# A hybrid encoder block on eight cores: waits of VectorE, ScalarE and GpSimd carried by the operations

**Profiler page.** One profiled execution on the slowest core, in us unless ns is written; L12 is line 12 of the kernel. 1 busy time (PEld: TensorE's weight loads), 2 busy tenths in 40 slices (PEclk: granted clock), 3 DMA queues, 4 the chain that ended last, 5 costly groups with the idle time before them and its releaser, 6 DMA issues.

```text
span 1066.5 us, 21120 instructions; the slowest of 8 cores (1037.2 to 1066.5 us)
## 1 busy us (share of the span) xinstructions
PE 761.5 (71%) x6726; PEld 458.2 (43%) x6726; DVE 425.7 (40%) x940; ACT 548.5 (51%) x916; POOL 378.3 (35%) x538
## 2 busy tenths in 40 slices
PE   0877786877988999989989868811375673576563
PEld 0444442322454566655556433411354452454442
DVE  4677764676033355544445324742121111121111
ACT  3677774555386899987779524420132221232221
POOL 3345454333165443433333000064333242233412
PEclk9999985888997999997889988865588887888876
DMA  8699988665899996799796499780279999999976
GB/s 191 151 166 153 140 98 119 106 109 92 118 114 110 108 102 103 133 141 107 111 119 98 131 337 342 247 161 28 71 178 257 245 248 257 257 240 263 253 184 97
DMA packets 57686, 172.89 MB, mean 162 GB/s; under 512 B 11301, under 2 KB 11813, under 8 KB 57045
## 3 DMA queue, kind: packets, MB, share of 16 engines
q0 software_dynamic: 27040, 88.73, 55.0%
q1 hardware_dynamic: 27657, 74.93, 24.4%
q10 hardware_dynamic: 2880, 7.87, 2.3%
HBM read 195.12 MB, written 85.31 MB: 263 GB/s over the span
## 4 chain that ended last, share of the span: by engine, by line
PE 31%; SPq 17%; ACT 12%; DVE 12%; issue 12%; DMA 11%; another core or an unknown queue 1%; POOL 1%; DVEq 1%; ACTq 0%; POOLq 0%
SPq L1196 16%; PE pb L992 8%; ACT pbuf L1035 7%; PE pb L1008 4%; DMA wsl<-w_bf 3%; DMA X<-x 3%; PE pb L700 2%; PE pb L1240 2%; DMA hs<-h_rows,LT 2%; PE pb L1545 2%; PE pb L680 1%; DMA out<-X 1%; DMA hq<-h_rows,LQ 1%; PE pb L685 1%
## 5 line engine op out<-in xcount | busy, mean ns | idle before, releaser
L1035 ACT ACTIVATE pbuf<-pb 128x1024 bf16<-128x1024 f32 x256 | 255.2, 1023 | 43.3 <-PE pb L992 37.4
L992 PE MATMUL pb<-qhT,khT 96*128 96x512 bf16 x512 | 167.7, 411 | 7.6 <-ACT pbuf L1035 5.1
L1008 PEld LDWEIGHTS pb<-vo,pbuf 128*128 128x128 bf16 x2048 | 104.3, 102 | 81.0 <-issue 29.1
L1594 ACT ACTIVATE xT<-pb 128x1024 bf16<-128x1024 bf16 x32 | 32.8, 1024 | 187.1 <-PE pb L1522 127.6
L1008 PE MATMUL pb<-vo,pbuf 128*128 128x65 bf16 x2048 | 112.0, 199 | 8.5 <-issue 7.6
L1462 POOL DMA_INDIRECT out<-yb,LT x32 | 50.8, 1586 | 174.2 <-DVE yb L1639 84.5
L1545 PE MATMUL pb<-xT,wsl 128*128 128x160 bf16 x1024 | 99.9, 262 | 12.5 <-DMA wsl<-w_bf 11.9
L318 POOL DMA_DIRECT2D w_bf<-w_exp x96 | 52.5, 549 | 138.2 <-PE pb L992 94.7
L1545 PEld LDWEIGHTS pb<-xT,wsl 128*128 128x128 bf16 x1024 | 90.8, 112 | 24.3 <-issue 19.3
L1639 DVE TENSOR_SCALAR yb<-pb,LT 128x512 f32<-128x512 f32 x32 | 24.0, 751 | 156.9 <-PE pb L1556 151.2
L1226 POOL DMA_INDIRECT lists<-ent,posA x32 | 32.1, 1003 | 121.0 <-DVE posA L1430 112.2
(11 more groups left out here) (235 smaller groups left out, 1461.6 us busy)
## 6 DMA issues: line engine op xcount, KB each, us to landing
w_bf<-w_exp POOLq DMA_DIRECT2D x96, 512.0 KB, 9.4
wsl<-w_bf SPq DMA_DIRECT2D x108, 384.0 KB
xt<-x SPq DMA_DIRECT2D x16, 512.0 KB, 10.9
X<-x SPq DMA_DIRECT2D x16, 512.0 KB, 5.9
out<-X SPq DMA_DIRECT2D x16, 512.0 KB, 9.3
wsl<-w_bf ACTq DMA_DIRECT2D x20, 384.0 KB
h_rows<-hb SPq DMA_DIRECT2D x16, 256.0 KB, 6.2
wo<-w_out POOLq DMA_DIRECT2D x1, 2048.0 KB
```

Of the source, the lines that this page charges most:

```text
L992: ins = e.matmul(PA[n % 2][:, kt * 512:(kt + 1) * 512], lhsT=khT[0:96, h, k * 128:(k + 1) * 128], rhs=qhT[0:96, h, qb * 512:(qb + 1) * 512 ...
L1008: ins = e.matmul(P[4 + par][:, q * 66:q * 66 + 65], lhsT=pbuf[m % 4][:, kt * 512 + q * 128:kt * 512 + (q + 1) * 128], rhs=vo[:, k, h, 0:65 ...
L1035: e.activation(out=pbuf[n % 4][:, :], in_=PA[n % 2][:, :], func=AF.Exp, scale=scale).then_inc(s("a_p"), 1)
L1594: e.activation(out=xT[:, i % 8, :, 0:MAIN], in_=Pb[tr_no(i) % 2][:, :].rearrange("p (c n) -> p c n", c=8), func=AF.Copy).then_inc(s("a_xT" ...
```

**Old kernel.**

- time, median of 3 runs: 1078.49 us (1072.94 to 1081.45)
- profiled execution, span: 1066.5 us (cores: 1037.2 to 1066.5 us)
- TensorE busy: 761.5 us (71%)
- ScalarE busy: 548.5 us (51%) in 916 instructions
- VectorE busy: 425.7 us (40%) in 940 instructions
- GpSimd busy: 378.3 us (35%) in 538 instructions
- chain that ended last, by engine: PE 31%; SPq 17%; ACT 12%; DVE 12%; issue 12%; DMA 11%
- chain, weight transfers of the experts (SPq L1196): 16%
- instructions in all: 21120

**Task.**

```python
def hybrid_mixer(h, positions, w_in, ...):
    proj = h @ w_in                                       # (B,S,1984)
    g_q, g_k, g_v, g_gate, g_lr_f, g_lr_b, m_q_a, m_kv_a, m_k_rope = jnp.split(proj, split_idx, axis=-1)
    lg_f = jax.nn.log_sigmoid((g_lr_f @ gla_gk_fwd_w + gla_gk_fwd_b).astype(f32)) / GLA_GATE_NORMALIZER
    ...
    o_fwd = gla_chunked(q, k, v, g_f, False)
    o_bwd = flip(gla_chunked(flip(q), flip(k), flip(v), flip(g_b), True))
    o_gla = rms_norm(o_gla, gla_out_gain) * jax.nn.silu(g_gate.reshape(B, S, GLA_HEADS, GLA_DV).astype(f32))
    mq = (rms_norm(m_q_a, mla_q_gain) @ mla_w_qb).reshape(B, S, MLA_HEADS, MLA_QK)
    mkv = (rms_norm(m_kv_a, mla_kv_gain) @ mla_w_kvb).reshape(B, S, MLA_HEADS, MLA_NOPE + MLA_V)
    ...
    mq = rms_norm(mq, q_norm_gain).astype(f32)            # and rotary embedding of 32 of the 96 columns
    mk = rms_norm(mk, k_norm_gain).astype(f32)
    mla_out = dense_block_attention(mq, mk, mv).astype(h.dtype)
    return jnp.concatenate([gla_out, mla_out], axis=-1) @ w_out

def hierarchical_moe(h, ...):
    p_group = jax.nn.softmax(t @ w_router_group + b_router_group, axis=-1)
    g_idx = jnp.argmax(p_group, axis=-1)
    ...
    top_v, top_i = lax.top_k(p_e, TOP_K_IN_GROUP)
    ...
    for gi in range(N_GROUPS):
        hid = jax.nn.silu(jnp.einsum('td,edf->tef', t, w_expert_gate[gi])) * jnp.einsum('td,edf->tef', t, w_expert_up[gi])
        hid = hid * gate[:, gi, :, None]
        out = out + jnp.einsum('tef,efd->td', hid, w_expert_down[gi])

def reference(x, ...):
    x = x + hybrid_mixer(rms_norm(x, norm1_gain[l]), ...)
    x = x + hierarchical_moe(rms_norm(x, norm2_gain[l]), ...)
```

**Patch.** Where an operation of VectorE, ScalarE or GpSimd stood behind `e.wait_ge(...)`, one wait is now attached to the operation itself by `._wait_ge(...)`; further waits of the same operation stay separate, ahead of it. `Chain.step` (operation, then wait) becomes `Chain.after` (the operation carries the wait for the chain's earlier ones). Waits of TensorE and SyncE, and those ahead of transfers, stay. The same is done in all stages; a cut:

```diff
-            def step(self, ins):
-                self.done(ins)
-                self.here()
+            def then(self, ins):
+                return ins._wait_ge(s(self.name), self.n)
+
+            def after(self, ins):
+                return self.done(self.then(ins))
...
         def act_proj(e):
             def root(t):
-                e.wait_ge(s("d_xt%d" % (t % 3)), 16 * (t // 3 + 1))
                 if t >= 2:
                     e.wait_ge(s("p_htr"), t - 1)
-                e.activation(out=hb[t % 2][:, :], in_=xt[t % 3][:, :], func=AF.Square, accum_out=ssq1[:, t:t + 1]).then_inc(s("a_rs"), 1)
-                e.wait_ge(s("a_rs"), 3 * t + 1)
-                e.activation(out=rs1[:, t:t + 1], in_=ssq1[:, t:t + 1], func=AF.Ln, scale=1.0 / D, bias=EPS).then_inc(s("a_rs"), 1)
+                e.activation(out=hb[t % 2][:, :], in_=xt[t % 3][:, :], func=AF.Square, accum_out=ssq1[:, t:t + 1])._wait_ge(s("d_xt%d" % (t % 3)), 16 * (t // 3 + 1)).then_inc(s("a_rs"), 1)
+                e.activation(out=rs1[:, t:t + 1], in_=ssq1[:, t:t + 1], func=AF.Ln, scale=1.0 / D, bias=EPS)._wait_ge(s("a_rs"), 3 * t + 1).then_inc(s("a_rs"), 1)
...
-            e.wait_ge(s("v_yy"), 1)
-            e.activation(out=cs[:, :, 48:64], in_=yy[:, :, :], func=AF.Sin).then_inc(s("a_cs"), 1)
+            e.activation(out=cs[:, :, 48:64], in_=yy[:, :, :], func=AF.Sin)._wait_ge(s("v_yy"), 1).then_inc(s("a_cs"), 1)
...
         def dve_proj(e):
-                e.wait_ge(s("a_rqk"), 2 * t + 2)
                     if t >= 2:
                         e.wait_ge(s("p_ktr"), t - 1)
                         e.wait_ge(s("g_rope"), 2 * (t - 1))
                     e.tensor_tensor(out=qkf[u][:, 8:16, 0:64], in0=P[5][:, :].rearrange("p (h d) -> p h d", h=8),
-                                    in1=bcast_ap(q_[:, 16:17], [[1, 8], [0, 64]]), op=ALU.mult).then_inc(s("v_qk"), 1)
+                                    in1=bcast_ap(q_[:, 16:17], [[1, 8], [0, 64]]), op=ALU.mult)._wait_ge(s("a_rqk"), 2 * t + 2).then_inc(s("v_qk"), 1)
...
         def act_att(e):
             for n in range(NST):
                 if n < 256:
-                    e.wait_ge(s("p_s"), n + 1)
                     if n >= 4:
                         e.wait_ge(s("p_pv"), n - 3)
-                    e.activation(out=pbuf[n % 4][:, :], in_=PA[n % 2][:, :], func=AF.Exp, scale=scale).then_inc(s("a_p"), 1)
+                    e.activation(out=pbuf[n % 4][:, :], in_=PA[n % 2][:, :], func=AF.Exp, scale=scale)._wait_ge(s("p_s"), n + 1).then_inc(s("a_p"), 1)
...
         def dve_route_top(e, c, q):
-                c.step(e.tensor_reduce(out=mx[:, 0:n], in_=src[:, 0:n, :], axis=AX.X, op=ALU.max))
-                c.step(e.tensor_tensor(out=c8[:, 0:n, :], in0=src[:, 0:n, :], in1=bl(mx[:, 0:n], 8), op=ALU.is_equal))
+                c.after(e.tensor_reduce(out=mx[:, 0:n], in_=src[:, 0:n, :], axis=AX.X, op=ALU.max))
+                c.after(e.tensor_tensor(out=c8[:, 0:n, :], in0=src[:, 0:n, :], in1=bl(mx[:, 0:n], 8), op=ALU.is_equal))
...
         def dve_exp(e):
                 if i < NE:
                     e.wait_ge(s("p_gu"), 2 * i + 2)
-                    e.wait_ge(s("a_sil"), i + 1)
                     if i >= 2:
                         e.wait_ge(s("p_y"), 4 * (i - 1))
-                    e.tensor_tensor(out=hid[i % 2][:, :], in0=sil[i % 2][:, :], in1=P[3][:, 0:2 * CAP], op=ALU.mult).then_inc(s("v_hid"), 1)
+                    e.tensor_tensor(out=hid[i % 2][:, :], in0=sil[i % 2][:, :], in1=P[3][:, 0:2 * CAP], op=ALU.mult)._wait_ge(s("a_sil"), i + 1).then_inc(s("v_hid"), 1)
```

More of the change, by code:

```diff
@@ L461, in act_proj @@
                     e.activation(out=vo[:, t, :, 0:64],
-                                 in_=P[6][:, :].rearrange("p (h d) -> p h d", h=8), func=AF.Copy).then_inc(s("a_v"), 1)
+                                 in_=P[6][:, :].rearrange("p (h d) -> p h d", h=8), func=AF.Copy)._wait_ge(s("p_up"), 4 * t + 4).then_inc(s("a_v"), 1)
                     q_ = stq[t % 4]
[L464 to L467, removed]
+                    e.activation(out=q_[:, 8:24], in_=q_[:, 8:24], func=AF.Ln, scale=1.0 / 96, bias=EPS)._wait_ge(s("v_ssum"), 2 * (t + 1)).then_inc(s("a_rqk"), 1)
+                    e.activation(out=q_[:, 8:24], in_=q_[:, 8:24], func=AF.Exp, scale=-0.5)._wait_ge(s("a_rqk"), 2 * t + 1).then_inc(s("a_rqk"), 1)
                 t = i + 2
@@ L536, in dve_proj @@
-            c.step(e.tensor_scalar(out=kk[:, :, :], in0=ang[:, :, :], scalar1=1.0 / (2 * PI), scalar2=None, op0=ALU.mult))
-            c.step(e.tensor_copy(out=ki[:, :, :], in_=kk[:, :, :]))
-            c.step(e.tensor_copy(out=kk[:, :, :], in_=ki[:, :, :]))
+                c.after(e.tensor_scalar(out=yy[:, :, :], in0=src, scalar1=shift, scalar2=None, op0=ALU.add))
+                c.after(e.tensor_scalar(out=m_[:, :, :], in0=yy[:, :, :], scalar1=PI, scalar2=None, op0=ALU.is_gt))
+                c.after(e.scalar_tensor_tensor(out=yy[:, :, :], in0=m_[:, :, :], scalar=-2 * PI, in1=yy[:, :, :], op0=ALU.mult, op1=ALU.add))
@@ new lines, in fold @@
+                c.after(e.tensor_scalar(out=m_[:, :, :], in0=yy[:, :, :], scalar1=-PI, scalar2=None, op0=ALU.is_lt))
+                c.after(e.scalar_tensor_tensor(out=yy[:, :, :], in0=m_[:, :, :], scalar=2 * PI, in1=yy[:, :, :], op0=ALU.mult, op1=ALU.add))
+                c.then(e.tensor_scalar(out=yy[:, :, :], in0=yy[:, :, :], scalar1=PI, scalar2=-PI, op0=ALU.min, op1=ALU.max)).then_inc(s("v_yy"), 1)
+            c.done(e.tensor_copy(out=posf[:, :], in_=posi[:, :])._wait_ge(s("d_pos"), 32))
@@ new lines, in dve_proj @@
+            pb_ = bcast_ap(posf[:, :], [[1, NT], [0, 16]])
+            c.after(e.tensor_tensor(out=ang[:, :, :], in0=pb_, in1=bcast_ap(invf[:, 0:16], [[0, NT], [1, 16]]), op=ALU.mult))
+            c.done(e.tensor_tensor(out=kk[:, :, :], in0=pb_, in1=bcast_ap(invf[:, 16:32], [[0, NT], [1, 16]]), op=ALU.mult))
+            c.after(e.tensor_tensor(out=ang[:, :, :], in0=ang[:, :, :], in1=kk[:, :, :], op=ALU.add))
+            c.after(e.tensor_scalar(out=kk[:, :, :], in0=ang[:, :, :], scalar1=1.0 / (2 * PI), scalar2=None, op0=ALU.mult))
@@ L539, in dve_proj @@
+            c.after(e.tensor_copy(out=ki[:, :, :], in_=kk[:, :, :]))
+            c.after(e.tensor_copy(out=kk[:, :, :], in_=ki[:, :, :]))
             C1 = 6.28125
-            c.step(e.scalar_tensor_tensor(out=rr[:, :, :], in0=kk[:, :, :], scalar=-C1, in1=ang[:, :, :], op0=ALU.mult, op1=ALU.add))
-            c.step(e.scalar_tensor_tensor(out=rr[:, :, :], in0=kk[:, :, :], scalar=-(2 * PI - C1), in1=rr[:, :, :], op0=ALU.mult, op1=ALU.add))
+            c.after(e.scalar_tensor_tensor(out=rr[:, :, :], in0=kk[:, :, :], scalar=-C1, in1=ang[:, :, :], op0=ALU.mult, op1=ALU.add))
@@ L542, in dve_proj @@
+            c.after(e.scalar_tensor_tensor(out=rr[:, :, :], in0=kk[:, :, :], scalar=-(2 * PI - C1), in1=rr[:, :, :], op0=ALU.mult, op1=ALU.add))
             fold(rr[:, :, :], 0.0)
@@ L634, in pool_proj @@
                 k_ = kg[t % 4]
-                e.wait_ge(s("v_ab"), 3 * (t + 1))
                 if t:
                     e.wait_ge(s("g_rope"), 2 * t)
-                c.done(tt(krA[:, :], k_[:, :], ck[:, t, 0:32]))
+                c.done(tt(krA[:, :], k_[:, :], ck[:, t, 0:32])._wait_ge(s("v_ab"), 3 * (t + 1)))
                 c.done(tt(krB[:, 0:16], k_[:, 16:32], ck[:, t, 32:48]))
                 c.done(tt(krB[:, 16:32], k_[:, 0:16], ck[:, t, 48:64]))
-                c.here()
-                c.done(tt(k_[:, :], krA[:, :], krB[:, :], ALU.add))
-                e.wait_ge(s("v_qk"), 5 * t + 4)
-                c.done(tt(rgA[:, :, :], rg[i][:, :, :], rows(cs[:, t, 0:32], 32)))
+                c.after(tt(k_[:, :], krA[:, :], krB[:, :], ALU.add))
+                c.done(tt(rgA[:, :, :], rg[i][:, :, :], rows(cs[:, t, 0:32], 32))._wait_ge(s("v_qk"), 5 * t + 4))
                 c.done(tt(rgB[:, :, 0:16], rg[i][:, :, 16:32], rows(cs[:, t, 32:48], 16)))
@@ L649, in pool_proj @@
                     e.wait_ge(s("p_ktr"), t - 1)
-                c.here()
-                tt(qkf[i][:, 0:8, 64:96], rgA[:, :, :], rgB[:, :, :], ALU.add).then_inc(s("g_rope"), 1)
-                e.wait_ge(s("a_rqk"), 2 * t + 2)
-                tt(qkf[i][:, 8:16, 64:96], rows(k_[:, :], 32), bcast_ap(stq[t % 4][:, 16:17], [[1, 8], [0, 32]])).then_inc(s("g_rope"), 1)
+                c.then(tt(qkf[i][:, 0:8, 64:96], rgA[:, :, :], rgB[:, :, :], ALU.add)).then_inc(s("g_rope"), 1)
+                tt(qkf[i][:, 8:16, 64:96], rows(k_[:, :], 32),
+                   bcast_ap(stq[t % 4][:, 16:17], [[1, 8], [0, 32]]))._wait_ge(s("a_rqk"), 2 * t + 2).then_inc(s("g_rope"), 1)
         NCQ = 8
@@ L1357, in dve_out @@
             dve_route_pos(e, c, 2)
-            e.wait_ge(s("p_rank"), 4)
-            c.step(e.tensor_copy(out=cntF[:, :], in_=P[7][:, 0:32]))
-            c.step(e.tensor_reduce(out=flagF[:, 0:1], in_=cntF[:, :], axis=AX.X, op=ALU.max))
```

(40 more changed lines are left out.)

247 lines of the change are left out of this document (71 added, 176 removed).

**Forecast.** The gain was taken as the sequencer time of waits lying open on the path. Terms 6 + 3 + 2 + 3 + 2 + 1 = 17 us took 1078.5 to about 1062 us, likely range 1046 to 1078 us.

**Effect.** New time over old: 0.9859, so faster.

The kernel after takes 1060.87 us (median of 20 runs; 1045.92 to 1086.42) against 1076.05 us before (20 runs). The ratio is 0.9859, with a 95% interval of 0.9818 to 0.9899: 15.2 us less between the medians. Ratios leave out executions in which one die ran at a lower clock, so a ratio can differ a little from that of two medians. The profiled execution of after has a span of 1053.7 us on its slowest core, core 2 (cores: 1016.9 to 1053.7 us).

A forecast was written before the change was run, and what follows sets the result against it.

The forecast's parts named there:

- Projection: Projection's latency chain between TensorE, VectorE and ScalarE: five to seven VectorE waits per tile, 0.3 to 0.4 us, about 6 us over 16 tiles.
- Gate stage: Gate stage, same hops as the projection: eight passes of about ten waits at 0.04 us, 3 us.
- Start: Position tables at the start: serial VectorE steps, and ScalarE's first table load can run ahead of the wait, 2 us.
- Routing: Routing: some 70 serial VectorE steps with 0.11 us between them; half of that gap should go, 3 us.
- Late instructions in routing: VectorE's 13.25 us stand in routing, read as late instructions; fewer instructions may shorten or move it, 2 us, wide spread.
- Attention: Attention: of 256 exponential calls with 43.3 us idle, about 50 really wait for TensorE; 2 us at most, 1 in sum.
- The experts: Expert stage: waits for weight transfers and gains nothing.
- The main way in which the time could have gone up: Attention: 256 exponentials, not made ready early, each lose about 0.07 us, 18 us, giving about 1090 us; slower by over 1%: 0.06.

**Why the time came out where it was predicted, and which terms did not.**

The main cause: a wait that stands as an instruction of its own, and has still to be passed when the event has come, costs 0.07 us on the chain, and the change takes most of these out of the projection and gate stages. By the start of attention this gave 9.6 us, as the mean of the cores, where the whole change measured 15.2 us. A dependent VectorE step with an operation of 0.29 us took 0.33 us with the wait in the operation, 0.40 us with one separate wait and 0.47 us with two. With the waits folded in the projection and gate stages alone, attention began 8.6 us earlier and the kernel had a ratio of 0.9819 (0.9746 to 0.9891, from runs of 1071.33 and 1071.73 us beside 1092.91 us); the whole change has 0.9859 (0.9818 to 0.9899). With nearly as many instructions as before, restored by waits that were already met, the kernel was still at 0.9893 (0.9840 to 0.9947). With each wait of the kernel before standing twice it was at 1.0145 (1.0068 to 1.0222).

The Trainium skill, Perfetto Trace Analysis, sections "Sequencer-only Instruction (DRAIN, etc)" and "DVE / Act Engine Instruction (TENSOR_ADD, Activation, etc)", draws the difference: an instruction of the sequencer alone holds the sequencer until its semaphores are met, while an operation of VectorE or ScalarE waits in a wait queue and leaves the sequencer free to decode the next. By that, the operation behind a separate wait is decoded only once the event has come, and a folded one is ready. The traces agree: the gap between two dependent VectorE operations is 0.11 us with a separate wait and 0.04 us without, and met waits between the operations left it at 0.04 us.

The prediction forecast 1062 us, 17 us less, by a sum over the stages; the measured median is 1060.87 us, 15.2 us less. Term by term:

- Projection, forecast 6 us. Measured 5.1 us: the loop over the tiles went from 127.5 to 122.4 us, 0.34 us per tile where 0.3 to 0.4 was counted. The size was right and the place wrong, and that the two met is luck. The prediction counted waits of VectorE; with these alone folded the loop fell by 1.7 us, with ScalarE's alone by 3.5 us. ScalarE's run of small operations for the norms, with a wait at nearly each of them, shrank from 2.15 to 1.80 us per tile. The squares for VectorE's sums stand behind it in ScalarE's order, and VectorE waited for them in the kernel before, 12 times and 25.8 us in all from 50 to 160 us of core 4. The chain of waits of the kernel before, as read from 60 to 80 us, names almost only VectorE and TensorE, which hid this.
- Gate stage, forecast 3 us. Measured 4.6 us, 82.5 to 77.9 us, of which 3 to 4 us by the estimate from cores at a like granted clock. So the term was right in size or a little small. It had counted ten waits a pass at 0.04 us; at 0.07 us the 3 to 4 us are five to seven, as an estimate. Either engine's waits alone gave 4.4 to 4.8 us, so they don't add up there.
- Start, forecast 2 us. The first transpose came 2.5 us earlier, and 1.1 us earlier with either ScalarE's or VectorE's waits folded alone. ScalarE's table load of 1.28 us now runs at 1.05 us and no longer behind VectorE's tables at 11.32 us. But the first up-projection matmul came at 42.6 us instead of 41.9 us, since TensorE waits ahead of it for the weights up to `wkvb`: 3.5 to 11.5 us on the cores of after, 0 to 6.4 us on those of before. The gain went into a longer wait for a transfer and is worth nothing in the end. That is a step of the prediction that failed: it left this transfer out.
- Routing, forecast 3 us (70 steps at half of 0.11 us are 3.9 us). The VectorE gap fell by more than the half that was forecast, by 0.07 us, and the last rank matmul comes some 4 us sooner behind the last output matmul. On cores without long idle times of VectorE this doesn't reach the end. There GpSimd runs 32 scatters back to back, one each 1.24 us, and the last positions lie ready for 9 us before it comes to them in the kernel before and for 12 us in the kernel after. The step that failed there is taking the whole serial chain of VectorE as the path: only its first group is, which sets when the scatters begin. On cores with long idle times, the slowest core of before among them, GpSimd did wait for VectorE (9.99 and 7.02 us), and the chain is on the path. Whether the 4 us count there isn't shown: with the waits of output and routing alone folded the ratio was 0.9958 (0.9882 to 1.0034).
- Late instructions in routing, forecast 2 us. VectorE's long idle times, up to 23 us at a time and on one die in each execution, did not go. In the kernels with fewer or more waits they were 9 to 42 us in all on the cores that had them, against 21 to 36 us before, with no order by the number of instructions. What starts them isn't shown here, nor is it shown that they are instruction fetches. Yet the 4.1 us by which the routing stretch fell lie on their die alone: there it took 63.3 to 85.5 us before and 61.4 to 62.9 us after, on the other die 56.1 to 57.9 and 57.1 to 59.1 us. That isn't a gain of the change, as far as is known: with only VectorE's waits of projection and gate folded, and routing unchanged, the cores with idle times took 61.3 to 65.5 us as well, and with only ScalarE's 63.4 to 85.1 us.
- Attention, forecast at most 2 us, 1 us in the sum. The exponentials take 1022 ns beside 1023, and their idle time is 40.0 us beside 43.3 us; the stage is 297.8 us beside 298.4 us with a scatter of 15 us and more between cores. There is nothing to be seen. That the back-to-back exponentials had their waits met already would explain it, but isn't shown.
- Left out of the sum: the output projection. From the last score matmul to the last output matmul it took 95.6 us beside 98.8 us. The kernels with that stage folded took 95.6, 96.8 and 96.9 us, those without 98.8, 99.5, 99.0 and 98.3 us, and the one with each wait twice 101.0 us. So 2 to 3 us seem to come from there. Each number is the mean of eight cores that scatter by 7 to 11 us, and where in the stage the waits lie open was not looked at.
- The experts, forecast nothing: 270.0 us beside 272.8 us, within the 9 us by which the cores scatter. No run of this stage's waits alone was made.

The main way in which the time could have gone up was that an operation that carries its wait is no longer made ready while the one before runs, 0.07 us for each of 256 exponentials. The exponentials' idle time fell by 3 us instead of growing by 18 us, so this isn't so.

The total was thus nearly right, and partly by luck. Up to attention 11 us were forecast and 9.6 us measured, with the start on no path and the gate stage somewhat larger. Behind attention 6 us were forecast, for routing, its late instructions and attention; the 5.6 us that the medians leave for it can't be put down to these terms, and the one stretch there that fell in all three kernels with its waits folded, the output projection, stood in no term.

**What to carry to other kernels.**

Count a separate wait at 0.07 us where it stands between the event that arrives last and the operation, and let the operation carry the semaphore that arrives last. A wait that is met while the engine is still busy with the operation ahead may stay as it is, at no cost that could be seen here; one that is met but follows an unmet wait costs the same 0.07 us. Look for runs of small dependent operations, of ScalarE as much as of VectorE. Check for each saved stretch who takes over: a weight transfer at the start and, on half of the cores, GpSimd's scatters in routing swallowed what was gained ahead of them. When several engines take turns in a loop, fold the waits of one engine at a time to see whose they are, since the chain of waits doesn't tell it well.

**What was not expected of the hardware.**

A table load of ScalarE goes ahead of a wait that is carried by the operation and stays behind one that stands alone: it began at 1.05 us against 11.32 us, for the same load of 1.28 us.

A separate wait costs 0.07 us behind the event, even as the second of two on the same semaphore (steps of 0.33, 0.40 and 0.47 us with none, one and two), and nothing that could be measured where it was met long before: some 1800 such waits more in the kernel left the tile loop at 122.2 us, beside 122.4 us.

The long idle times of VectorE in routing fell on cores 4 to 7 in some executions and on cores 0 to 3 in others, and the cores of the other die had 3.3 us of it at most.
